# One block's expert gates by scatter, the closing norm inside the expert program, prompt latent attention in 96 dimensions

## The diff under test

Three edits.

1. **96 dimensions.** The latent query is made for the 64 sample tokens alone (8 small matmuls into two banks, two DVE copies). `w_ukT` is transposed (4 transposes, one ACT copy to `w_uk`), and four matmuls of 128x512 (`head_keys`) give each head pair's 64-column keys, which ACT evicts into `khs` (96 rows, four heads each), after copying the rotated key (32 rows) in for four heads at once. The queries go to `qh`, 96 rows a head: rows 0 to 63 by ACT from `up_mm`, rows 64 to 95 from the rope queries, which now take eight transposes a prompt block and one ACT copy of 32x1024. A score is one matmul of 96 rows and the mask.
2. **Gates.** With `SCATTERED = 1`, block 2's gates are not built by units: SP writes four 2 MB blocks of zeros to `gates` in `peer_select` (behind the weight loads 2 to 5), DVE computes places (`places`), and POOL issues 128 indirect DMAs, each adding 128 single floats into the table; each head's 16 wait for those before. 48 units are left, of blocks 3 and 4. The plan `BESIDE`: block 2's parts in steps 0 to 11, block 3's in 13, 15 to 35, then from step 39 on one job a step, a part or a unit, until step 122. ACT, not POOL, issues the six remaining 2 MB stores, the last in the loop of step 125. SP's gate loads and POOL's first row gathers wait for all stores and scatters. The ring is used in turn (`r % RING`); rounds: nine rows in quarters 2 to 25, eight in 26 to 30, none in 31.
3. **Norm.** `final_norm` is gone. Its work follows in `peer_experts`, buffers in the ring: the sparse blocks are squared and scaled as soon as their rows are added; the sums of blocks 2, 3 and 4 are released one by one (`sum_done`).

```diff
-                    M(bank(b, L), qlT[:, hd, toks(t)], kT[:, 0, 0:L], start=True, stop=False)
-                    M(bank(b, L), qrT[32 * r:32 * r + 32, c, toks(t)], kT[32 * r:32 * r + 32, 1, 0:L],
-                      start=False, stop=False)
+                    M(bank(b, L), qh[:, hd, toks(t)], khs[hd // 4][:, hd % 4, 0:L], start=True, stop=False)
...
+                for j in range(2):
+                    nc.scalar.activation(qh[0:64, 2 * p + j, :], PS[64 * j:64 * j + 64, o:o + SEQ], ACT.Copy)
+                nc.scalar.activation(qnTs[:, p, :], PS[:, o + SEQ:o + NTOK], ACT.Copy).then_inc(S["up_ev"], 1)
+            def keys_out(p):
+                if p % 2 == 0:
+                    nc.scalar.activation(khs[p // 2][64:96], kT[64:96, 1, 0:SEQ].unsqueeze(1).broadcast_to([32, 4, SEQ]),
+                                         ACT.Copy)
+                act.wait_ge(S["kn_mm"], p + 1)
+                for j in range(2):
+                    last = nc.scalar.activation(khs[p // 2][0:64, 2 * (p % 2) + j, :],
+                                                bank(1 + p % 3, p0=64 * j, p1=64 * j + 64), ACT.Copy)
+                last.then_inc(S["kh_ev"], 1)
+            act.wait_ge(S["uk_tp"], 1)
+            nc.scalar.activation(w_uk, bank(6), ACT.Copy).then_inc(S["uk_ev"], 1)
+            for p in range(2):
+                keys_out(p)
+            for t in range(4):
+                act.wait_ge(S["qr_tp"], t + 1)
+                nc.scalar.activation(qh[64:96, :, toks(t)], PS[0:32, 6 * BANK:8 * BANK]
+                                     .rearrange("p (h r) -> p h r", h=8), ACT.Copy).then_inc(S["qr_ev"], 1)
...
+            pe.wait_ge(S["up_ev"], 4)
             for hd in range(8):
...
+                last = M(bank(7 * j, NS, p * NS), w_ukT[64 * j:64 * j + 64, p, :], qnTs[64 * j:64 * j + 64, p, :],
+                         start=True, stop=True)
+            def head_keys(p):
+                pe.wait_ge(S["uk_ev"], 1)
+                if p == 3:
+                    pe.wait_ge(S["kh_ev"], 1)
+                M(bank(1 + p % 3), w_uk[:, p * P:(p + 1) * P], kT[:, 0, 0:SEQ], start=True, stop=True)\
+                    .then_inc(S["kn_mm"], 1)
+            for p in range(3):
+                head_keys(p)
...
-                    for a in range(2):
-                        last = TR(bank(7, R, a * R), qr[0:R, a * P:(a + 1) * P], I)
+                    for a in range(8):
+                        last = TR(PS[0:32, 6 * BANK + a * P:6 * BANK + (a + 1) * P], qr[:, a * 32:(a + 1) * 32], I)
...
+                if u == 2:
+                    sp.wait_ge(C.sems["zero"], 1)
+                if 2 <= u < 2 + 4 * SCATTERED:
+                    sp.dma_start(T["gates"][u - 2].rearrange("p (a j) n -> p a (j n)", a=8),
+                                 zeros[:].unsqueeze(1).broadcast_to([P, 8, 512])).then_inc(C.sems["zeroed"], 16)
...
+    BESIDE = {k: ("part", 0, k) for k in range(CHOICE_PARTS)}
+    BESIDE.update({(1 + 2 * k) + CHOICE_PARTS: ("part", 1, k) for k in range(CHOICE_PARTS)})
+    jobs = [("part", 2 + k // CHOICE_PARTS, k % CHOICE_PARTS) for k in range(3 * CHOICE_PARTS)]
+    for u in range(NU):
+        jobs.insert(2 * u + (u < 32), ("unit", u, None))
+    for k, job in enumerate(jobs):
+        BESIDE[3 * CHOICE_PARTS + 3 + k] = job
...
+        return 0 if i < 2 or i == QG - 1 else 9 if i < 26 else 8
...
-            sp.wait_ge(S["gw_done"], NU)
+            for k in range(2):
+                sp.wait_ge(gw_out[k], 16 * NOWN // 2)
+            sp.wait_ge(S["sc_out"], 16 * SCATTERED * NSLOT)
...
+            sp.wait_ge(S["sp_done"], NR)
+            sp.dma_start(ring(0), T["norm_final"].broadcast_to([P, D])).then_inc(S["g_in"], 16)
+            for t in range(NBLK):
+                sp.wait_ge(S["y_done"], t + 1)
...
+            def scatter(n, s):
+                if s % PK == 0 and s:
+                    pool.wait_ge(S["sc_out"], 16 * (NSLOT * n + s))
+                places = T["gates"].rearrange("u p j (n o) -> (u p j n) o", o=1)
+                pool.indirect_dma_start(places, bass.IndirectOffsetOnAxis(ap=idxG[:, n, s:s + 1], axis=0),
+                                        gD[:, n, s:s + 1], None, compute_op=ALU.add).then_inc(S["sc_out"], 16)
+            def gather_v(r):
+                s, b = divmod(r, 2)
+                if r >= RING:
+                    pool.wait_ge(S["sp_done"], r - RING + 1)
...
+            pool.wait_ge(S["idx_done"], 2)
+            for k in range(2):
+                pool.wait_ge(gw_out[k], 16 * NOWN // 2)
+            for r in range(RING):
+                gather_v(r)
...
+            def store_own(w):
+                act.wait_ge(S["gt_ev"], UC * (w + 1))
+                act.dma_start(T["gates"][NCH - NOWN + w].rearrange("p j n -> p (j n)"),
+                              gst[:, w % 2].rearrange("p j n -> p (j n)")).then_inc(gw_out[w % 2], 16)
...
+            act.wait_ge(S["sp_done"], NR)
+            for t in SPARSE:
+                square(t)
+            for b, t in enumerate(DENSE):
+                act.wait_ge(S["y_added"], b + 1)
+                act.wait_ge(S["sq"], t - 1)
+                square(t)
...
+            dve.wait_ge(S["g_in"], 16)
+            for t in SPARSE:
+                scale_out(t)
             for b, t in enumerate(DENSE):
...
+                dve.wait_ge(S["sum_done"], b + 1)
...
+            for t in DENSE:
+                scale_out(t)
```

More of the change, by code:

```diff
@@ L1454, in peer_select @@
         sc = sb("sc", [P, NBLK, 2 * PH, NKEY])
+        zeros = sb("zeros", [P, 512])
         ident = C.ident
@@ L1477, in _ @@
             pool.memset(st[:, 19:20], -0.5).then_inc(S["ms_done"], 1)
+            pool.memset(zeros[:], 0.0).then_inc(C.sems["zero"], 1)
             for t in range(NBLK):
@@ L1737, in known_below @@
             return isinstance(x, int) and x < n
-        def earlier_rounds(n, i):
-            return sum(1 for j, m, _, _ in ROUNDS if m == n and j < i)
         @block.sync
@@ L1825, in _ @@
                 gather_act(e)
-            for r in range(RING, len(ROUNDS)):
+            for r in range(RING, NR):
                 if ahead + r - RING < 2 * NSLOT:
                     gather_act(ahead + r - RING)
-                gather_v(*ROUNDS[r])
+                gather_v(r)
+            pool.wait_ge(S["half"], 1)
+            for t in range(NBLK):
+                R = rows(t)
+                pool.wait_ge(S["sq"], t + 1)
+                nc.gpsimd.tensor_scalar(st[0:R, 5 + t:6 + t], st[0:R, t:t + 1], 1.0 / D, EPS, ALU.mult, ALU.add)\
+                    .then_inc(S["ms"], 1)
+                pool.wait_ge(S["ms"], t + 1)
+                nc.gpsimd.tensor_tensor(st[0:R, 10 + t:11 + t], st[0:R, 5 + t:6 + t], st[0:R, 19:20], ALU.pow)\
+                    .then_inc(S["rstd"], 1)
         @block.scalar
@@ L1872, in _ @@
                     high_u(s + 3)
-                at = choice_at(s - 1) if s else None
-                if at and at[1] == 2:
-                    choice_exp(A, act, C, at[0])
-                at = choice_at(s - 2) if s > 1 else None
-                if at and at[1] == CHOICE_PARTS - 1 and at[0] < len(DENSE):
-                    choice_out(A, act, C, at[0], bank(0), (IT, JT, cT))
-                if 0 <= s - UNIT_AT - 3 < NU:
-                    unit_out(s - UNIT_AT - 3)
+                n = beside(s - 1, "part", 2)
+                if n is not None:
+                    choice_exp(A, act, C, n)
+                n = turned(s - 2)
+                if n is not None:
+                    choice_out(A, act, C, n, bank(0), (IT, JT, cT))
+                u = beside(s - 3, "unit")
+                if u is not None:
+                    unit_out(u)
+                    if u % UC == UC - 1:
+                        store_own(u // UC)
             for k in range(2):
@@ L1891, in _, with square @@
                 high_v(s)
+            def square(t):
+                R = rows(t)
+                A(ring(6 + t % 2)[0:R], h[0:R, t, :], ACT.Square, accum_out=st[0:R, t:t + 1]).then_inc(S["sq"], 1)
+            act.wait_ge(S["sp_done"], NR)
[5 more added lines that the diff above has]
+                square(t)
         @block.vector
@@ L1918, in one_hots, with places @@
                 last.then_inc(S["oh_done"], 1)
+            def places(n):
+                dve.wait_ge(C.sems["sel_done"], n + 1)
+                dve.wait_ge(S["goff"], 5)
+                V.scalar_tensor_tensor(out=eF[:, n, :], in0=C.sel[:, 0, :], scalar=float(NKEY), in1=C.sel[:, 1, :],
+                                       op0=ALU.mult, op1=ALU.add).then_inc(S["goff"], 1)
+                dve.wait_ge(S["goff"], 6 + n)
+                V.tensor_scalar(idxG[:, n, :], eF[:, n, :], float(CH), goff[:, 4 + n:5 + n], ALU.mult, ALU.add)\
+                    .then_inc(S["idxG_done"], 1)
             def indices(b):
@@ L2056, in down @@
                                      skip_group_check=True)
-                last.then_inc(S["v_mm"], 1)
+                    if final and t != DENSE[-1]:
```

(12 more changed lines are left out.)

263 lines of the change are left out of this document (114 added, 149 removed).

## What the kernel has to compute

```
q = (rms_norm(cq) @ w_uq)                      # per head 64 "nope" and 32 "rope" columns
q_lat = einsum('bthn,chn->bthc', q_nope, w_uk) # 128 latent columns per head
s = (q_lat . ckv + rope(q_rope) . kr) * 96**-0.5, causal, softmax, values from ckv, w_uv
...                                            # sparse (DSA) heads, output projection, memory attention
PEER: 8 heads, each picks 16 of 128*128 experts per token; gate g = softmax of the picks
      h += sum_e g_e * gelu(x . u_e) * v_e
y = rms_norm(h)
```

## Where the time went without the edit

| what | value |
|---|---|
| median of 3 runs | 2543.65 us (2536.95 to 2546.5) |
| the profiled execution | 2538.88 us |
| its span, first to last instruction | 2537.2 us |
| PE busy | 2286.5 us, 90% |
| DVE busy | 1718.9 us, 68% |
| ACT, POOL busy | 894.8 and 814.8 us |
| mean granted TensorE clock | 0.925 of 2.4 GHz |
| first pass of the experts, second pass | about 1115 to 1579 us, 1595 to 2518 us |
| latent attention of the prompt | 246.6 to 366 us |

### One profiled run, no edit

The page is one execution under the profiler, slowest core; times in us unless marked ns, Lnnn a source line. Parts: engine busy times, 40 slices in busy tenths (PEclk is TensorE's granted clock), DMA queues, the critical chain, the costliest instruction groups (busy, mean ns, idle before and its releaser), DMA issues. The chain is left out here.

```text
span 2537.2 us, 38493 instructions
## 1 busy us (share of the span) xinstructions
PE 2286.5 (90%) x13109; PEld 1848.4 (73%) x13111; DVE 1718.9 (68%) x3540; ACT 894.8 (35%) x1419; POOL 814.8 (32%) x849
## 2 busy tenths in 40 slices
PE   6987998888669888969999999899999999999997
PEld 3533445365455457969999998788888888888886
DVE  2325875489511335779999983478898877877786
ACT  2112233211122223335666653334444334344342
POOL 1001003441120002300000001777778777773221
PEclk9987789988777678989999999999999999999998
DMA  4000001544245011136776777569999998889994
GB/s 187 12 6 17 1 7 52 160 126 142 67 133 220 5 35 60 59 102 191 241 243 225 258 252 270 188 223 357 344 360 342 324 322 314 317 312 313 322 313 145
DMA packets 218108, 479.92 MB, mean 189 GB/s; under 512 B 30817, under 2 KB 123362, under 8 KB 216034
## 3 DMA queue, kind: packets, MB, share of 16 engines
q1 hardware_dynamic: 157506, 306.22, 36.3%
q0 software_dynamic: 54688, 165.59, 18.2%
q10 hardware_dynamic: 5760, 6.29, 0.8%
HBM read 436.26 MB, written 41.74 MB: 188 GB/s over the span
## 5 line engine op out<-in xcount | busy, mean ns | idle before, releaser
L2037 PE MATMUL psC<-xh,Uh 128*128 128x256 f32 (+1 forms) x2048 | 615.4, 301 | 43.3 <-DVE Ul L1900 41.7
L2037 PE MATMUL psC<-xh,Ul 128*128 128x256 f32 (+1 forms) x2048 | 607.4, 297 | 0.0
L2037 PE MATMUL psC<-xl,Uh 128*128 128x256 f32 (+1 forms) x2048 | 606.8, 296 | 0.0
L2037 PEld LDWEIGHTS psC<-xh,Uh 128*128 128x128 f32 x2048 | 389.1, 190 | 57.7 <-DVE Ul L1900 28.6
L2037 PEld LDWEIGHTS psC<-xh,Ul 128*128 128x128 f32 x2048 | 389.1, 190 | 5.0
L2037 PEld LDWEIGHTS psC<-xl,Uh 128*128 128x128 f32 x2048 | 389.0, 190 | 0.0
L1805 POOL DMA_INDIRECT ring<-in_peer_v,idxV x256 | 292.0, 1141 | 254.2 <-DVE h L1946 169.2
L1813 POOL DMA_INDIRECT aS<-acts,idxA x256 | 328.6, 1284 | 126.9 <-issue 77.7
L1900 DVE TENSOR_TENSOR Ul<-rU,Uh 128x1024 fp32r<-128x1024 f32 x256 | 311.9, 1219 | 74.6 <-ACT Uh L1841 74.2
L1946 DVE SCALAR_TENSOR_TENSOR h<-ring,wS,h 128x1024 f32<-128x1024 f32 x256 | 328.6, 1286 | 35.0 <-DMA ring<-in_peer_v,idxV 33.7
L1841 ACT ACTIVATE Uh<-rU 128x1024 fp32r<-128x1024 f32 x256 | 270.2, 1055 | 138.1 <-DMA rU<-in_peer_uT 133.5
(11 more groups left out here) (274 smaller groups left out, 3557.3 us busy)
## 6 DMA issues: line engine op xcount, KB each, us to landing
rU<-in_peer_uT SPq DMA_DIRECT2D x256, 512.0 KB, 5.1
rV<-in_peer_v SPq DMA_DIRECT2D x128, 512.0 KB, 4.8
gates<-gst POOLq DMA_DIRECT2D x10, 2048.0 KB, 9.7
gr<-gates SPq DMA_DIRECT2D x32, 640.0 KB, 7.9
arena<-in_poolM SPq DMA_DIRECT2D x128, 128.0 KB, 2.1
acts<-stage SPq DMA_DIRECT2D x32, 512.0 KB, 4.9
wraw<-in_w_pq SPq DMA_DIRECT2D x16, 512.0 KB, 3.5
arena<-in_w_in SPq DMA_DIRECT2D x8, 884.0 KB, 15.8
```

The source lines that it names most:

```text
L2037: last = M(bank(6 + k, hi - lo), a[:, at, c], x[:, d, lo:hi], start=(d == 0 and a is Uh and x is xh), stop=(d == KD - 1 and x is xl))
```

## Timing with the edit

Run time went down by 2.2%.

The changed kernel takes 2484.29 us (median of 4 runs, 2482.5 to 2485.73) against 2541.36 of the kernel before (4 runs): ratio 0.9777, 95% interval 0.9762 to 0.9791. The forecast was 2487. The profiled execution took 2482.96 us (span 2481.3), 55.9 us of span less than before.

What follows compares the result with a forecast made beforehand. PE was taken to bound both expert passes, with DVE nearly full in the first, and the latent attention to be mixed. Terms summed to -53.5 us from 2538.9, 2485.4, written as 2487 on the median's scale; range 2466 to 2512.

Steps and rivals of the forecast that it cites:

- Units and slips: First expert pass: 32 fewer units at 0.89 us of PE, -28.5 us; slips from late DVE, -10 (5 to 13).
- Norm: After PE's last matmul: squares and scalings start earlier, last scaling at +7.4 to +9 us; -7 us (-5 to -8.5).
- Scatters: POOL in the first pass: 128 scatters at 1.58 us, 202 us, at most 282 with round trips; hidden.
- The seam: Between the expert passes: gathers and SP's loads wait for the last gate store; +10 us (+4 to +18).
- sharing costs 1 to 6 more: Between the passes: SP's last weight tile shares the queues with 5 MB of gathers, 1 to 6 us more.
- Just in time: After the seam: first weights of the sparse rows ready at about +68 us, needed by DVE at about +75.
- Ahead of the attention: Before the latent attention: queries and keys -3 us, rope loop +5.9, evictions +1; with semaphores +5 (0 to +9).
- eight cost 1.95: Rope loop: eight transposes at 0.24 us each cost 1.95 us, so each of four blocks grows by 1.47.
- Latent attention: Prompt's 32 latent units: shorter scores save 6.5 us in the first 24 and 6 in the last eight, -12.5 together.
- rival (c): Latent attention gains nothing, as PE's granted clock falls from 0.74 towards 0.5; 2499 us, 13%.
- Second pass: Nine instead of ten gathered rows a quarter shorten PE's 7.6 us of waits for weight halves; -4 us (0 to -7.6).
- (b): Rival: the seam eats more, gates late, gathers in one heap, PE at half clock; +25 instead of +10, 2502 us, 17%.

Runs made afterwards that it cites:

- the early tile alone: Changed kernel, with SP issuing the weight tile of the second pass's third step before its waits for activation and gate stores; 2482.37 us, ratio 0.977.

## Afterwards

### Why the prediction was right, and where it was not

- **Units and slips: right.** Read from the first pass in the two traces; no run undid it alone. 32 fewer units at 0.89 us, -28.5; the slips fell from 27.0 to 8.9 us, 18.1, of which 6.9 are the stall that the ring's gathers had made and 11.2 the term given as 10.
- **Norm: right.** -6.6 for -7 (the old tail, read as 15.5 us, was 15.3); the last scaling 8.6 us after PE, within 7.4 to 9. Undoing it gives the same.
- **Scatters: right in that they are hidden, wrong in price.** 2.5 us each for 1.58, and their end 49 us before the pass's, not 150. The step that failed is "nearest row: the gathers of single floats": adding is dearer than reading, and round trips held the next sixteen up by 5.3 us, for the first of them. The 6.4 us a scatter that elements one after the other would have given did not come either.
- **The seam: mechanism right, size off.** +15 for +10, within +4 to +18. The late store, the five loads behind it and the sharing with 5 MB of gathers stand in the trace as written. Two terms were mis-sized, and in opposite directions. The store landed in 6.4 us, not 10, so SP's first gate load comes 4.8 us after the last gelu where it came 0.9 after it, 3.9 us later and not 7.5. And "sharing costs 1 to 6 more" came to 12 (19.7 us for a tile that took 7.5). Bytes over rate would have told it: ten rows, two gates tiles, two tiles of v rows and the weight tile are 8.1 MB, 21 us at the 390 GB/s seen here and 23 at the 360 of the busiest slices of the kernel before. The Trainium skill, "DMA: Bandwidth & Descriptors", Specifications, states a fabric ceiling of 435 GB/s and some 358 GB/s of HBM for a core. The measurement decides: the seam's mean of 348 GB/s lies just under the second figure, but from 1526 to 1546 us the queues moved 394, so it was no limit here; all of it lies under the first.
- **"Just in time" was the sentence to follow up.** The forecast had the first weights of the sparse rows at +68 us, needed at +75, and took it as good. That was a second limit beside the seam. It shows in the three repairs that brought nothing (holding the gathers back, and thinning them without and with the early tile), each with a wait of DVE of 14 to 20 us for a gathered row; with the early tile alone that wait was 6.5 us.
- **Ahead of the attention: wrong, outside its bounds.** Forecast +5 (0 to +9), measured -5.4. The step that failed is "eight cost 1.95", the price at half clock: the earlier trace rows come from a stretch whose clock is 0.50. In the changed kernel the loop had full clock, and a block took 3.35 us instead of 3.83. Eight transposes cost 0.89 us instead of the forecast's 1.95, the matmuls behind them 1.03 instead of 1.92, and the wait for the rotation stayed 1.44. The index scores start 12.3 us sooner (215.76 for 228.03): 6.0 us by queries and keys, forecast as 3, 3.5 by the rope loop, forecast as 6.9 longer, and 2.7 by the values `Vm`, which the sum left at nothing. Some 7 us of that go again in the index scores, 25.7 us at 0.57 where they took 18.6 at full clock, another term that stood at nothing. Together, -6.0 - 3.5 - 2.7 + 6.9 is the measured -5.4 within rounding: two terms that the forecast did not have, and one of the wrong sign. The price of eight transposes was the old level of the clock carried over, though the sentence on full clock stood beside it.
- **Latent attention: -8.3 for -12.5.** Units 1 to 24 gave 4.3 for 6.5, the last eight 4.0 for 6. The clock in the first fell from 0.74 to 0.64 with the work, as rival (c) said, so part of it came true without eating all. The Trainium skill, "TensorE: Matmul & The Clock Gate", The HAM clock gate, says that the gate follows how busy PE has been recently. The latent units agree with it (83 of 95 us busy at 0.74 before, 69 of 94.5 at 0.64 now); the index scores, 23.9 of 25.7 us busy at 0.57, do not by themselves.
- **Second pass: -3.5 for -4, for another reason.** The waits for weights went altogether (7.6 us between 1600 and 1900 in the earlier trace rows, none now), and 0.04 us a step came on top, 127 times, from buffers that had moved. Whether the thinner rounds, the new order of the ring or the later start took the waits away was not tried.
- **Two bounds were added up wrongly.** All good bounds together give -76, not -74, and the high end, (b), (c), zeros at +5 and slips at -5, is 2524, not 2519. Neither touches the forecast.

### What to carry to other kernels

When a repair of a seam brings nothing, look for the second chain of the same length before giving up the first: follow the new wait to an engine that waits for nothing, here POOL with a list of 74 issues. Price moved transfers by their bytes over the rate that the queues show, in one sum over all that start together. And price PE work at both clock levels if the edit changes what stands before it.

### What the runs showed of the hardware that was not expected

- With the buffers of the second pass 384 bytes lower in SBUF the same 40 matmuls take 7.23 instead of 7.19 us a step, 4.4 us of the kernel. Which buffer and what property of its address matters was not tried.
- An indirect write of 128 single floats costs POOL 1.29 us on average, with an add 1.88; at the least 0.95 and 1.54.
- In the changed kernel the clock of TensorE fell from full to half at 219.5 us, with PE busy 3.4 us of the 4 from 214 to 218 and nine tenths of the time behind the fall. In the twelve others with the new latent attention it fell between 220 and 222.5 us, and filler matmuls ahead of it changed nothing.
- With 40 instead of 64 columns ahead, POOL's closing drain takes 8.43 us instead of 5.16, in all three versions that have it.
